# Router logits with standing weights, z as channel tiles, head norms by quarters, and an earlier first weight chunk

**Profile.** How to read it: one execution, slowest core, us unless ns; L and a number is a source line. 1 busy time by engine, 2 the same in 40 slices (tenths; PEclk the granted TensorE clock), 3 DMA queues, 4 the chain that set the end, 5 groups by cost and what they waited for, 6 DMA issues and landing times. The chain is left out here.

```text
span 2261.1 us, 30178 instructions
## 1 busy us (share of the span) xinstructions
PE 2119.4 (94%) x10759; PEld 1716.7 (76%) x10759; DVE 1748.9 (77%) x1807; ACT 1409.5 (62%) x1509; POOL 501.1 (22%) x325
## 2 busy tenths in 40 slices
PE   8999967989899999999998999999899999999996
PEld 7777756878588888888884777768588888888882
DVE  5388876563899998899984785563899888999886
ACT  3344546353377888887875338753388888788862
POOL 0000040001223333333330001111133333333323
PEclk9999978999899999999999999999899999999998
DMA  4121011140199999999974231060299999999966
GB/s 160 47 59 53 29 30 64 18 199 38 67 387 395 379 384 385 394 391 393 385 263 177 94 112 31 26 245 38 99 378 392 381 383 398 380 397 389 389 234 245
DMA packets 133822, 526.11 MB, mean 233 GB/s; under 512 B 36816, under 2 KB 41328, under 8 KB 99952
## 3 DMA queue, kind: packets, MB, share of 16 engines
q1 hardware_dynamic: 114736, 491.47, 57.2%
q0 software_dynamic: 19008, 33.60, 3.9%
HBM read 505.33 MB, written 51.92 MB: 246 GB/s over the span
## 5 line engine op out<-in xcount | busy, mean ns | idle before, releaser
L2316 DVE TENSOR_TENSOR w_lo_e<-raw,w_hi_e 128x2048 fp32r<-128x2048 f32 x192 | 439.0, 2292 | 53.9 <-ACT w_hi_e L2267 48.3
L2267 ACT ACTIVATE w_hi_e<-raw 128x2048 fp32r<-128x2048 f32 x192 | 367.6, 1917 | 123.6 <-PE ps L1482 99.6
L1480 PE MATMUL ps<-w_hi_e,x_hi_e 128*128 128x512 f32 x1024 | 406.2, 397 | 7.5 <-DVE x_lo_e L2321 5.1
L1482 PE MATMUL ps<-w_hi_e,x_lo_e 128*128 128x512 f32 x1024 | 399.7, 390 | 0.0
L1481 PE MATMUL ps<-w_lo_e,x_hi_e 128*128 128x512 f32 x1024 | 399.4, 390 | 0.0
L2316 DVE TENSOR_TENSOR w_lo_e<-raw_more_e,w_hi_e 128x2048 fp32r<-128x2048 f32 x128 | 292.7, 2287 | 47.4 <-ACT w_hi_e L2267 45.5
L2267 ACT ACTIVATE w_hi_e<-raw_more_e 128x2048 fp32r<-128x2048 f32 x128 | 245.7, 1920 | 18.8 <-PE ps L1482 15.6
L2171 POOL DMA_INDIRECT expert_rows<-hT,idx_e x64 | 97.5, 1523 | 668.5 <-ACT hT L2281 668.5
L1480 PEld LDWEIGHTS ps<-w_hi_e,x_hi_e 128*128 128x128 f32 x1024 | 192.8, 188 | 46.7 <-DVE x_lo_e L2321 5.5
L1482 PEld LDWEIGHTS ps<-w_hi_e,x_lo_e 128*128 128x128 f32 x1024 | 192.6, 188 | 41.3
L1481 PEld LDWEIGHTS ps<-w_lo_e,x_hi_e 128*128 128x128 f32 x1024 | 193.0, 188 | 37.8
(11 more groups left out here) (444 smaller groups left out, 4299.3 us busy)
## 6 DMA issues: line engine op xcount, KB each, us to landing
raw<-in_moe_w_up SPq DMA_DIRECT2D x126, 1024.0 KB, 7.7
raw_more_e<-in_moe_w_down SPq DMA_DIRECT2D x64, 1024.0 KB, 7.7
raw_more_e<-in_moe_w_gate SPq DMA_DIRECT2D x62, 1024.0 KB, 7.1
hT<-in_moe_w_gate SPq DMA_DIRECT2D x62, 1024.0 KB
raw<-in_moe_w_down SPq DMA_DIRECT2D x62, 1024.0 KB, 8.7
y_c_e<-expert_rows SPq DMA_DIRECT2D x32, 512.0 KB, 11.0
h_rows<-h SPq DMA_DIRECT2D x24, 512.0 KB, 3.3
w_ch<-in_w_ch SPq DMA_DIRECT2D x17, 512.0 KB, 3.6
```

Source lines behind the costliest of these rows:

```text
L1480: pe.matmul(out, lhs[0], rhs[0], start=start, stop=False)
L1482: return pe.matmul(out, lhs[1], rhs[0], start=False, stop=stop)
L2267: act.activation(w_hi[:, p.split, :], ring[p.raw], ACT.Copy).then_inc(taken, 1)
L2316: v.tensor_tensor(w_lo[:, p.split, :], ring[p.raw], w_hi[:, p.split, :].bitcast(F32), ALU.subtract).then_inc(split, 1)
```

**Old kernel.**

- median of 3 runs: 2266.29 us (2264.17 to 2267.21)
- profiled execution: 2263.03 us, span 2261.1 us
- TensorE busy (PE): 2119.4 us, 94%
- VectorE busy (DVE): 1748.9 us, 77%
- ScalarE busy (ACT): 1409.5 us, 62%
- GpSimd busy (POOL): 501.1 us, 22%
- granted TensorE clock, mean: 0.972 of full speed
- HBM: 246 GB/s over the span

**Task.**

```python
# hybrid block: one input projection, then attention on (aq, ak, av) and a delta rule on the rest
proj = x @ w_in
aq, ak, av, bqkv, bz, bbeta, ba = jnp.split(proj, HYB_SPLITS, axis=-1)
q, k = rope(aq, positions), rope(ak, positions)
qkv = silu(causal_conv(bqkv, conv_w))
bq, bk, bv = jnp.split(qkv, 3)                 # 4 heads of 128 each
bq = l2norm(bq) * (128 ** -0.5)                # x * rsqrt(sum(x * x) + eps), per head
bk = l2norm(bk)
o = gated_delta_rule(bq, bk, bv, g, beta)
o = o * rsqrt(mean(o * o) + eps) * norm_g * silu(z)
y = concat([ya, yb]) @ w_out

# each layer's router, on the normalised h
group_logits = h @ rg_w + rg_b                 # 4 groups
expert_logits = h @ re_w + re_b                # 4 x 8 experts
# top group, then its top 2 experts, whose SwiGLU outputs are added by their gates
```

**Modification.**

- z is no longer made by frame tiles ahead of the chunks. It becomes four of now 21 chunks, channels on the partitions, two of them first and two last; the k chunks stand together, and then the v chunks. The SiLU of z is taken at the eviction.
- The product with z moves behind the transpose and eviction of the delta rule's output.
- The sum of squares of a q or k chunk is now four plain fp32 matmuls, one for each quarter of the frames, each into 32 partitions of one bank. Root and reciprocal run over 256 columns instead of 1,024; the result goes to DRAM and comes back to all partitions. The split of the squares into high and low parts is gone.
- The first quarter of x comes in two halves, and the first chunk's weights are loaded ahead of x's last quarter.
- The logits of seven of eight frame tiles have the router weights, padded to 64 columns, as loaded weights; even blocks of channels add up in partitions 0 to 63, odd ones in 64 to 127. ScalarE copies the result, and one more matmul adds the halves and turns them back to frames on partitions.

```diff
-ORDER = [("r", 0), ("q", 0), ("r", 1), ("q", 1), ("r", 2), ("q", 2), ("r", 3), ("r", 4), ("q", 3),
-         ("k", 0), ("v", 0), ("k", 1), ("v", 1), ("k", 2), ("v", 2), ("k", 3), ("v", 3)]
+ORDER = [("z", 0), ("z", 1), ("r", 0), ("q", 0), ("r", 1), ("q", 1), ("r", 2), ("q", 2), ("r", 3), ("r", 4), ("q", 3),
+         ("k", 0), ("k", 1), ("k", 2), ("k", 3), ("v", 0), ("v", 1), ("v", 2), ("v", 3), ("z", 2), ("z", 3)]
...
+        acc, sq, tmp = work[:, 0, :], work[:, 1:3, :], work[:, 3, :]
+        QUARTER = SEQ // 4
+        norm = m.h[:, 2, 0:2 * QUARTER].rearrange("p (j f) -> p j f", j=2)
+        group = lambda q: slice(SUB * q, SUB * (q + 1))
+        quarter = lambda q: slice(QUARTER * q, QUARTER * (q + 1))
+        finished = lambda n: ahead(n, "rqkv")
...
                 for q in range(4):
                     cols = slice(2 * q * P, 2 * (q + 1) * P)
-                    sp.dma_start(hT[:, :, cols], a["xT"][:, :, cols]).then_inc(s_x[q], 16)
-                for k in range(2):
-                    sp.dma_start(w_z[:, 4 * k:4 * k + 4, :], a["w_z"][:, 4 * k:4 * k + 4, :]).then_inc(s_wz[k], 16)
+                    if q == 0:
+                        sp.dma_start(hT[:, 0:KC // 2, cols], a["xT"][:, 0:KC // 2, cols]).then_inc(s_x_first, 16)
+                    some = slice(0 if q else KC // 2, KC)
+                    if q == 3:
+                        sp.dma_start(w_ch[:, 0], a["w_ch"][0]).then_inc(s_w[0], 16)
+                    sp.dma_start(hT[:, some, cols], a["xT"][:, some, cols]).then_inc(s_x[q], 16)
+                sp.dma_start(w_ch[:, 1], a["w_ch"][1]).then_inc(s_w[1], 16)
...
+                def spread_norm(n):
+
+                    k = ahead(n, "qk")
+                    sp.wait_ge(inverted, k + 1)
+                    sp.dma_start(row_dram[k], norm[0:P:SUB, n % 2, :]).then_inc(s_row, 16)
+                    sp.wait_ge(s_row, 16 * (k + 1))
+                    sp.dma_start(sq[:, n % 2, :], row_dram[k].rearrange("q f -> (q f)").partition_broadcast(P)).then_inc(s_bc[n % 2], 16)
+
+                for n in range(2, N_CH):
+                    sp.wait_ge(proj, NT + n - 1)
                     sp.dma_start(w_ch[:, n % 2], a["w_ch"][n]).then_inc(s_w[n % 2], 16)
-                    if n >= 2 and KIND[n - 2] == "r":
+                    if KIND[n - 2] == "r":
                         turn_halves(n - 2)
+                    if n >= 3 and KIND[n - 3] in "qk":
+                        spread_norm(n - 3)
...
-                        if g == NT:
-                            pe.wait_ge(z_split, c + 1)
-                        if g < NT:
-                            mm = pe.matmul(ps[:, g % 4, 0:P + 8], hT[:, c, cols], w_vs[:, c, :], start=(c == 0), stop=(c == KC - 1))
-                        else:
-                            mm = three(pe, ps[:, g % 4, :], (x_hi[c][:, cols], x_lo[:, c, cols]),
-                                       (w_z_hi[:, c, :], w_z_lo[:, c, :]), c == 0, c == KC - 1)
+                        if t == 0 and c % 4 == 0:
+                            pe.wait_ge(s_x[0] if c else s_x_first, 16)
+                        mm = pe.matmul(ps[:, t % 4, 0:P + 8], hT[:, c, t * P:(t + 1) * P], w_vs[:, c, :],
+                                       start=(c == 0), stop=(c == KC - 1))
...
                 def main(n):
                     pe.wait_ge(w_split, n + 1)
-                    pe.wait_ge(evac, 2 * NT if n < 2 else 2 * NT + n - 1)
-                    for c in range(KC):
-                        for u in range(2):
-                            cols = slice(u * HALF, (u + 1) * HALF)
-                            mm = three(pe, ps[:, 2 * (n % 2) + u, :], (w_hi(n)[:, c, :], w_lo[:, n % 2, c, :]),
-                                       (x_hi[c][:, cols], x_lo[:, c, cols]), c == 0, c == KC - 1)
+                    pe.wait_ge(evac, NT if n < 2 else NT + n - 1)
+                    for c, u in ([(c, u) for c in range(KC) for u in range(2)] if n else
+                                 [(c, u) for u in range(2) for c in range(KC)]):
+                        cols = slice(u * HALF, (u + 1) * HALF)
+                        if n == 0 and c == 0:
+                            pe.wait_ge(x_split, 4 * u + 4)
+                        mm = three(pe, ps[:, 2 * (n % 2) + u, :], (w_hi(n)[:, c, :], w_lo[:, n % 2, c, :]),
+                                   (x_hi[c][:, cols], x_lo[:, c, cols]), c == 0, c == KC - 1)
                     mm.then_inc(proj, 1)
...
                 def after(n):
-                    if KIND[n] in "qk":
-                        if ahead(n, "qk") == 0:
-                            pe.wait_ge(s_in, 64)
-                            pe.wait_ge(ones_out, 1)
-                        pe.wait_ge(sq_split, ahead(n, "qk") + 1)
-                    else:
-                        pe.wait_ge(silu, ahead(n, "qkv") + 1)
-                    if n >= 2:
-                        pe.wait_ge(fin, n - 1)
+                    pe.wait_ge(silu, ahead(n, "qkv") + 1)
+                    if KIND[n - 2] == "v":
+                        pe.wait_ge(fin, finished(n - 1))
+                    elif KIND[n - 2] in "qk":
+                        pe.wait_ge(rooted, ahead(n - 1, "qk"))
                     b = 4 + 2 * (n % 2)
                     if KIND[n] in "qk":
-                        for u in range(2):
-                            cols = slice(u * HALF, (u + 1) * HALF)
-                            pe.matmul(ps[:, b + u, :], ones[:], sq_hi[:, cols], start=True, stop=False)
-                            mm = pe.matmul(ps[:, b + u, :], ones[:], sq_lo[:, n % 2, cols], start=False, stop=True)
+                        for q in range(4):
+                            mm = pe.matmul(ps[group(q), b, 0:QUARTER], m.c(C_ONES, SUB), sq[:, n % 2, quarter(q)],
+                                           start=True, stop=True)
                     else:
                         for t in range(NT):
                             mm = pe.transpose(ps[:, b + t // 4, (t % 4) * P:(t % 4 + 1) * P],
...
                 for n in range(N_CH):
                     main(n)
-                    if n and KIND[n - 1] != "r":
+                    if n and KIND[n - 1] in "qkv":
                         after(n - 1)
-                after(N_CH - 1)
...
-                    if g == NT - 2:
-                        for c in range(KC):
-                            act.wait_ge(s_wz[c // 4], 16)
-                            act.activation(w_z_hi[:, c, :], w_z[:, c, :], ACT.Copy).then_inc(z_taken, 1)
-                    if g == NT:
+                    if t == NT - 3:
                         take_w(0)
...
+                take_w(1)
...
+                def tables():
+                    act.wait_ge(ang, 1)
+                    act.activation(sin, sin, ACT.Sin).then_inc(trig, 1)
+                    act.activation(cos, cos, ACT.Sin).then_inc(trig, 1)
...
 
                 def root(n):
                     act.wait_ge(post, ahead(n, "qkv") + 1)
-                    act.wait_ge(fin, n)
-                    act.activation(tmp.rearrange("p (u f) -> p u f", u=2), ps[:, 4 + 2 * (n % 2):6 + 2 * (n % 2), :],
+                    before = [b for b in range(n % 2, n, 2) if KIND[b] in "qk"]
+                    if before:
+                        act.wait_ge(s_row, 16 * (ahead(before[-1], "qk") + 1))
+                    act.activation(norm[:, n % 2, :], ps[:, 4 + 2 * (n % 2), 0:QUARTER],
                                    ACT.Sqrt, bias=eps[:, 0:1]).then_inc(rooted, 1)
...
+                    if kind == "z":
+                        act.activation(z[:, i, :].rearrange("p (u f) -> p u f", u=2), out, ACT.Silu).then_inc(evac, 1)
...
                     if n + 2 < N_CH:
                         take_w(n + 2)
-                    kind, i = ORDER[n]
-                    if kind != "r":
+                    if n == 0:
+                        tables()
+                    if kind in "qkv":
                         act.wait_ge(conv, ahead(n, "qkv") + 1)
                         if kind != "v":
                             kq = int(kind == "q")
                             steps.link(act.activation(bkq[:, kq, i, :], acc, ACT.Silu))
+                        if finished(n - 1):
+                            act.wait_ge(fin, finished(n - 1))
+                        if kind != "v":
                             act.activation(sq[:, n % 2, :], bkq[:, kq, i, :], ACT.Square).then_inc(silu, 1)
-                            act.wait_ge(silu, ahead(n, "qkv") + 1)
-                            summed = [b for b in range(n) if KIND[b] in "qk"]
-                            if summed:
-                                act.wait_ge(post, ahead(summed[-1], "qkv") + 1)
-                            act.activation(sq_hi, sq[:, n % 2, :], ACT.Copy).then_inc(sq_taken, 1)
                         else:
                             act.activation(sq[:, n % 2, :], acc, ACT.Silu).then_inc(silu, 1)
...
                     if q == 2:
-                        for c in range(KC):
```

(167 more changed lines are left out.)

58 lines of the change are left out of this document (20 added, 38 removed).

**Outcome.** New time over old: 0.9859, so faster.

The changed kernel takes 2234.04 us (2233.29 to 2235.61, four runs) against 2266.72 us: ratio 0.9859, 95% interval 0.9845 to 0.9873, 32.7 us faster. The profiled executions are 2263.03 us before and 2233.29 us after, 29.7 us apart. The forecast was 2241 us with a range from 2230 to 2252.

The account below looks back on a forecast made before the run. TensorE was taken to bound the projection and both route stages. Terms of -11.8, -6.9, -4 and -6 us, plus 3 us for new waits, made about -26 us: 2241 us, range 2230 to 2252.

Parts of the forecast that it names:

- some 2.5 us: End of the input projection: what remains of the 15.1 us gap, a SiLU eviction and its table load.
- 5.6 us of waits at the sums of squares: Input projection: TensorE's wait for the low half of the squares, which goes; part of -6.9 us.
- 1.3 us at x's first half: Projection's start: x's first quarter in halves comes some 1.3 us sooner, 512 KB at the page's 390 GB/s.
- -4 us for eight: Projection's sums of squares, 0.93 us a chunk: as four narrow tiles they gain if column tiles overlap.
- off the path: Quarter norms also cut a 1,024-column reciprocal, which is not on the path; no gain counted.
- 7 to 3: Route stages' logits: odds that two column halves overlap; without overlap +0.3 us a tile, +4 us.
- weighted forecast of -6 us: Both route stages: -9.8 us with overlap and +4 us without, at odds of 7 to 3.
- the likely branch: Route stages: halves overlap, 2.0 to about 1.0 us a tile, fold 0.3 us; -9.8 us for 14 tiles.
- Three us were held back for new waits: +3 us for norm rows through DRAM holding back weight loads, SiLU tables, and gate ahead of the next state.
- The prediction's worst case: DRAM trip delays weight loads, 4 us more per q and k chunk, no tile overlap: about 2275 us; slower 0.03.
- -22.7 us: Input projection: end -11.8 us, waits and x's start -6.9 us, sums of squares -4 us.
- the sum of -25.7 us: Whole kernel: projection terms, -6 us for the logits and +3 us for new waits; given as about -26 us.

**Why the prediction was right.**

The main cause of the 32.7 us is the input projection, which ends 23.85 us earlier: TensorE no longer stands idle behind the last v chunk, and no longer waits at the sums of squares. Taken one after the other, z's last two chunks at the end bring the next stage forward by 11.74 us (289.90 to 278.16, both with the norms of before), the quarter norms then by another 8.77 us (278.16 to 269.39), and the new start and z as chunks by 3.34 us (293.24 to 289.90). These three make the 23.85 us. Each holds to about 1 us only: in seven executions with the same start the main products begin between 23.61 and 24.91 us. The new logits give 7.0 us more: with the logits of before put back alone the kernel took 2241.02 us.

**The end of the projection.** The prediction said that everything behind the last v chunk would run under z's matmuls, with a 15.1 us gap falling to some 2.5 us, -11.8 us with the transposes that come into the stream. The gap fell to 1.5 us, and with the norms of before z's place was worth 11.74 us. That the two numbers agree is luck in part. The table load that was counted in the 2.5 us didn't come: the SiLU eviction follows at once, which is 1 us more gained. And the last key chunk's sum of squares, 0.93 us that had run inside the gap, came into the stream, which was not counted. With the quarter norms and the k chunks together the same move is worth only 6.67 us (276.06 to 269.39), because with z in front the gap then is 10.7 us and not 15.15 us. The two gains overlap by 5.1 us, and neither may be added at its full price.

What took these 4.4 us out of the gap is open. With z in front, the norms of before and k and v in turn, VectorE was in a key norm's reciprocal until 287.2 us and took the last product only at 288.36 us. With quarter norms and the k chunks together no reciprocal stands there at all: the last one had ended 27 us before the last chunk's matmuls did. Norms and order changed together, and no run separates them. With quarter norms but k and v in turn, the norm row's way through DRAM would stand at the end, and the gap would be 14.5 to 15.7 us by an estimate from the trace with z last; that points to the order.

**The waits and the start.** The prediction counted 5.6 us of waits at the sums of squares and 1.3 us at x's first half. The waits are all gone. With the split of the squares and the full reciprocal put back they returned, 5.8 us; with k and v in turn alone they did not. The start was mis-sized: the first half of x came 4.15 us earlier (10.36 to 6.21 us), not 1.3 us. The 390 GB/s behind the estimate was not the rate of the first microseconds: the changed kernel's w_vs and first half, 544 and 512 KB, had landed by 6.2 us. Of that 1.6 us were lost again: the products with the v and gate columns last 17.8 us here (6.21 to 24.01) in place of 16.7 us, and 0.62 us pass with no releaser shown ahead of the first main product. The longer products are not a fixed price of the change: in the other six executions with this start they last 16.6 to 17.7 us. The main products begin 2.54 us earlier. A wait of 0.8 us for the eviction of z before the first chunk went too, which was not counted.

**The sums of squares.** Predicted -4 us for eight, from 0.93 us each to under a half of it. By busy time each takes 0.64 us, -2.3 us for eight. By the starts around it the gain is smaller: where nothing waited, 1.38 us passed before from the product ahead to the second product behind (229.71 to 231.09), now 1.23 us (207.90 to 209.13), -1.2 us for eight. The narrow tiles do overlap: the eight passes of 256 columns take 0.64 us here, and eight full-width passes of 256 columns in the kernel before took 1.89 us. The estimate set too low what is left. Waits and sums together were put at -9.6 us. By the starts around the eight sums, with the norms of before against the quarter norms and z last in both, they gave 8.5 us, nearly all of the quarter norms' 8.77 us.

**The quarter norms' reciprocal.** The prediction called the 1,024-column reciprocal off the path. At the end of the projection this holds once z is last: with the norms of before the gap was 1.5 us too. In the stream it does not hold, as these rows of the kernel before show:

```profile
196.87 6.55 DVE L529 RECIPROCAL w_z<-w_z 128x1024 f32<-128x1024 f32 x1
...
204.59 1.22 DVE L1487 TENSOR_TENSOR w_z_r<-w_z,h_r 128x1024 fp32r<-128x1024 f32 x1
...
205.86 0.50 PE L362 MATMUL ps<-h_r,ones 128*128 128x512 f32 x1 [2.83 <-DVE w_z_r L1487]
```

VectorE ran the reciprocal of the chunk before, then its product, and only then the low half that TensorE waited for: 2.83 us, the longest of the five waits. The other four, 0.7 to 0.8 us each, came behind rotary work on VectorE. The sum did not miss them, since it had all 5.6 us as waits for the split; no run has the split without the long reciprocal.

**The logits.** The prediction gave 7 to 3 that two column halves run side by side, from 2.0 to 1.0 us a tile, -0.7 us with the fold. They do: with all blocks in one half the same passes took 13.7 us for seven tiles and not 7.7 us, and the kernel 2249.95 us. The Trainium skill, "TensorEngine Tiling (Array Packing)", section Key Properties, says that different tiles can load weights and multiply in parallel, and section Theoretical Speedup gives up to 2x for a dimension of at most 64; the trace agrees with 1.8x (13.7 to 7.7 us). The gain was mis-sized, since 2.0 us was the group's busy time and the stream was held only 1.78 us: it is now 1.03 us and 0.14 us of fold with a restart, and the two stages became 2.9 us and 3.0 us shorter from the first to the last transposes, 0.42 us a tile. That the weighted forecast of -6 us met this is luck in part: the likely branch alone said -9.8 us.

**New waits, and the way to be slower.** Three us were held back for new waits. None came in the projection: the sums stand 11.86 us apart (196.36 to 208.22 us) with no wait of TensorE, so the norm rows' way through DRAM is covered; ScalarE waited up to 3.3 us for a chunk's weights, and the low half was ready before TensorE wanted it. What did come is 1.1 us in the delta rule, where the lead falls from 24.0 us to 22.9 us. At its end the last product with z now follows the last eviction of the transposed output: from the end of the last transposes to the next stage's first matmul 2.8 us pass (450.59 to 453.43) in place of 2.1 us (474.14 to 476.27). The other 0.4 us was not followed up. The prediction's worst case, 4 us more for each of eight chunks and no overlap of the tiles, was given as about 2275 us; its own terms (-26, +32, and +10 for the logits) add up to 2282 us.

The forecast was 2241 us and the result 2234.04 us. For the projection -22.7 us met 23.85 us by terms that erred both ways, and the route stages came as forecast. Of the sum of -25.7 us and the 32.7 us measured, 7.0 us apart, 1.2 us lie in the projection, 2.0 us are held-back waits that did not come, and 1.0 us is in stages that the change does not touch, less 0.2 us in the route stages. The other 3.0 us lie in the executions that were profiled: the one before took 2263.03 us, 3.7 us below its median, the one after 2233.29 us, 0.8 us below.

**What to carry to other kernels.**

A stage that ends in a chain of work on other engines can be closed with a piece of its own work that needs little behind it: here two z chunks, which only need one eviction, took the place of the last v chunk and brought the next stage 6.7 to 11.7 us forward. Before two gains at one stage's end are added, ask which of them ends last once the other is in: here 11.74 us for z's place and 13.84 us for the norms with the order of the chunks, each measured alone, made 20.51 us together. And price a group on the path by the distance between the starts around it, not by its busy time.

**What was not expected of the hardware.**

- The reciprocal of 1,024 f32 columns takes 6.55 us on VectorE, a product with a scalar of the same size 0.75 us: 8.7 times. Over 256 columns it takes 1.75 us. A product of two tensors of that size takes 1.22 us, so the ratio is 5.4 against that. The Trainium skill, "VectorE: DVE Perf Modes", section First, the fixed hardware budget, tells of an iterative division with a repeat count of 8; the rows show that a reciprocal is much slower, but the ratio depends on the row it is held against, and none shows the count.
- A matmul over 64 partitions between products over 128 cost the stream more than one over 128: 0.66 us against 0.38 us from the product ahead to the product behind, though it does half the work. The Trainium skill, "TensorEngine Tiling (Array Packing)", section Key Properties, says that a change of the tiling mode drains TensorE; this pair of rows agrees, but no run here tells a drain from another cause.
- Two column halves of plain fp32 passes gain 1.8 times; four narrow tiles of 32 columns took a third of what full-width passes of the same length took, 0.64 against 1.89 us, and not a quarter.
